# The running sums of an SSD layer: products on the matrix engine, or rows read back by DMA and masked on GpSimd

## The diff under test

Instead of four matmuls for each chunk, the running sums are transposed once, evacuated by ScalarE, and stored to DRAM. For each group and chunk a DMA reads back eight rows of 128 sums, broadcast to all 128 partitions, into one of two buffers `sums`. GpSimd masks a buffer in place with two `affine_select` of 128 x 512. ScalarE takes the exponential from there. The preparation of the masks, `cumB` and the selectors goes. Four orders change: TensorE does `next_part(i)` of a state step first and `y_diag(0)` already ahead of the last step; ScalarE does `conv_lat(G, 1)` and a weight split behind the squares of chunk 1; the loads of `Y1raw` of the last projection are issued one product earlier; the first half of the context split of layer 1 comes ahead of the last `out_added` of layer 0. The core of the diff:

```diff
+        sums = sbuf(s, "sums", [P, 2, DIRS * GH * P])
+        arrived = sbuf(s, "arrived", [P, 2])
...
+        def sums_load(g, c):
+            if not (isinstance(g, int) and g == 0 and c < 2):
+                sp.wait_ge(s_decays, LT * g + c - 1)
+            rows = io["sum_spill"][c].rearrange("(d n) l -> d n l", d=DIRS)[:, ds(GH * g, GH)].rearrange("d n l -> d (n l)")
+            sp.dma_start(sums[:, c % 2, :].rearrange("p (d x) -> p d x", d=DIRS), rows.partition_broadcast(P)).then_inc(s_x_or_sums_loaded[c % 2], 16)
+
         def group_loads(g, last):
             for c in range(2 if last else 6):
+                sums_load(g - 1, 2 + c) if c < 2 else None
+                if c == 2 or last and c == 1:
+                    if last:
+                        tile_load(6 * g + 4 + c, (4 + c) % 3)
+                    sums_load(g, 0)
+                    sums_load(g, 1)
+                    if last:
+                        continue
                 tile_load(6 * g + 4 + c, (4 + c) % 3)
...
-        group_loads(0, False)
+        for c in range(6):
+            if c == 4:
+                sp.wait_ge(s_sum_rows, 2)
+                sp.dma_start(io["sum_spill"].rearrange("c r l -> r c l"),
+                             sum_rows.rearrange("r (c l) -> r c l", c=LT)).then_inc(s_sum_rows, 16)
+            if c == 5:
+                sp.wait_ge(s_sum_rows, 18)
+                sums_load(0, 0)
+                sums_load(0, 1)
+            tile_load(4 + c, (4 + c) % 3)
...
+        sums_load(SSM_GROUPS - 1, 2)
+        sums_load(SSM_GROUPS - 1, 3)
...
         def decays(g, c):
-            act.wait_ge(s_log_decays, LT * g + c + 1)
+            act.wait_ge(s_sums_masked, LT * g + c + 1)
             if c:
                 act.wait_ge(s_decays_summed, LT * g + c)
             for d in range(DIRS):
                 for h in range(GH):
                     x = slice((d * GH + h) * P, (d * GH + h + 1) * P)
-                    last = A_.activation(E[:, x], psT[:, x], ACT.Exp, bias=GP[:, R_LOG + c, d, h:h + 1])
+                    last = A_.activation(E[:, x], sums[:, c % 2, x], ACT.Exp, bias=GP[:, R_LOG + c, d, h:h + 1])
             last.then_inc(s_decays, 1)
...
-            if 1 <= k < HEADS - 1:
+            if 1 <= k < FILL1:
                 y1_load(k + 1)
+            elif FILL1 <= k < HEADS - 2:
+                y1_load(k + 2)
...
-                if c == 1 and not last:
-                    conv_lat(G, 1)
-                    ssm_hi(2 * g + 3, 0, 0)
...
                 squares(g, c)
+                if c == 1 and not last:
+                    conv_lat(G, 1)
+                    ssm_hi(2 * g + 3, 0, 0)
                 y_norm(g, c)
...
-            out_added(0, t, X1, Yo)
+            if t < TT - 1:
+                out_added(0, t, X1, Yo)
+        h1_ctx_split(0)
+        out_added(0, TT - 1, X1, Yo)
...
+        def sums_masked(g, c):
+            pool.wait_ge(s_x_or_sums_loaded[c % 2], X_LOADED + 16 * (2 * g + c // 2 + 1))
+            G_.tensor_tensor(arrived[:, c % 2:c % 2 + 1], half[:, 0:1], half[:, 1:2], ALU.add)
+            for d in range(DIRS):
+                sign = 1 - 2 * d
+                x = sums[:, c % 2, d * GH * P:(d + 1) * GH * P].rearrange("p (h l) -> p h l", h=GH)
+                last = G_.affine_select(out=x, in_=x, compare_op=ALU.is_ge, fill=masked, base=0, pattern=[[0, GH], [sign, P]],
+                                        channel_multiplier=-sign)
+            last.then_inc(s_sums_masked, 1)
+
+        def ssd(g, first, last):
             pool.wait_ge(s_group_columns, g + 1)
             pool.wait_ge(s_tokens_out, 3 * g + 2)
             weighted(g, 0)
             weighted(g, 1)
+            if first:
+                sums_masked(g, 0)
             weighted(g, 2)
             weighted(g, 3)
             weighted(g, 4)
+            if first:
+                sums_masked(g, 1)
             for i in range(1, STEPS):
                 state_lo(g, i)
+                if i == 2:
+                    sums_masked(g, 2)
             for c in range(LT):
                 n = LT * g + c
                 if c == 0:
                     times_d(g, 0)
                 if c < LT - 1:
                     times_d(g, c + 1)
+                if c == 0:
+                    sums_masked(g, 3)
                 pool.wait_ge(s_y_squares, n + 1)
                 G_.tensor_tensor(yvv[:, 0:1], yss[:, 0:1], tiny[:], ALU.add).then_inc(s_y_variance, 1)
                 pool.wait_ge(s_y_variance, n + 1)
                 inv_sqrt(yrs[:, 0:1], yvv[:, 0:1], 1, s_y_rstd)
+            if not last:
+                sums_masked(g + 1, 0)
+                sums_masked(g + 1, 1)
...
         def tokens(g, i):
             pe.wait_ge(s_conv_done, 4 * g + i + 1)
-            if i:
+            if i or not isinstance(g, int):
                 pe.wait_ge(s_tokens_out, 3 * g + i)
+            if i == 0 and not isinstance(g, int):
+                pe.wait_ge(s_b_tokens_lo, g)
...
-            def log_decays(c):
-
-                if c == 0:
-                    pe.wait_ge(s_sum_rows, 5)
-                    pe.wait_ge(s_b_tokens_lo, g + 1)
-                    pe.wait_ge(s_group_columns, g + 1)
-                else:
-                    pe.wait_ge(s_decays, LT * g + c)
-                for d in range(DIRS):
-                    bank = psT[:, d * 512:(d + 1) * 512]
-                    PE_.matmul(bank, identr[:], negr[:, d, :].unsqueeze(1).broadcast_to([P, GH, P]), start=True,
-                               stop=False, skip_group_check=True)
-                    last = PE_.matmul(bank, gsel[:, d:d + 1].broadcast_to([P, P]), cumB[:, c].rearrange("p h l -> p (h l)"),
-                                      start=False, stop=True, skip_group_check=True)
-                last.then_inc(s_log_decays, 1)
...
-            log_decays(0)
+            pe.wait_ge(s_sum_rows, 2)
...
-                    log_decays(1)
-                if i == STEPS - 1:
+                next_part(i)
+                if i == STEPS - 2:
                     pe.wait_ge(s_tokens_lo, g + 1)
                     y_diag(0)
...
-                if c < LT - 2:
-                    log_decays(c + 2)
```

More of the change, by code:

```diff
@@ L224, in build @@
         Hhi = sbuf(s, "Hhi", [P, LT, DIRS, GW], f32r)
-        cumT = Hhi[:, 0].rearrange("p d x -> p (d x)")
         Hlo = sbuf(s, "Hlo", [P, LT, DIRS, GW], f32r)
         Wm = sbuf(s, "Wm", [P, GH * P])
+        sum_rows = Wm[0:2 * SSM_HEADS, :]
         Mf = sbuf(s, "Mf", [P, GH * P])
@@ L252, in build @@
     s_small_loaded = sem("small_loaded")
-    s_x_loaded = [sem(f"x_loaded{t}") for t in range(TT // 2)]
+    s_x_or_sums_loaded = [sem(f"x_or_sums_loaded{t}") for t in range(TT // 2)]
     s_raw_weights_loaded = [sem(f"raw_weights_loaded{i}") for i in range(NR)]
@@ L307, in build @@
     USES_SSM = [n + 2 * KT // NR for n in USES_OUT0]
-    TRI_STEPS = 11
+    TRI_STEPS = 5
+    X_LOADED = 32
     Q_OUT1 = W_OUT1 - W_SSM
@@ L367, in build @@
                                     sem("state_lo"))
-    s_log_decays, s_decays, s_decays_summed, s_cb_decayed, s_cb_decayed_hi, s_cb_decayed_lo = (sem("log_decays"), sem("decays"), sem("decays_summed"),
+    s_sums_masked, s_decays, s_decays_summed, s_cb_decayed, s_cb_decayed_hi, s_cb_decayed_lo = (sem("sums_masked"), sem("decays"), sem("decays_summed"),
                                              sem("cb_decayed"), sem("cb_decayed_hi"), sem("cb_decayed_lo"))
@@ L416, in x_load @@
         def x_load(t):
-            sp.dma_start(X0[:, t, :], io["xc"][t]).then_inc(s_x_loaded[t // 2], 16)
+            sp.dma_start(X0[:, t, :], io["xc"][t]).then_inc(s_x_or_sums_loaded[t // 2], 16)
         for k in range(3):
@@ L632, in _ @@
         for t in range(TT):
-            act.wait_ge(s_x_loaded[t // 2], 32)
+            act.wait_ge(s_x_or_sums_loaded[t // 2], 32)
             A_.activation((hhi, hlo)[t % 2][:, t - t % 2:t - t % 2 + 2, 0:512], X0[:, t, :].rearrange("p (a b) -> p a b", a=2),
@@ L1107, in ssd @@
                 conv_tanh(G, 3)
+            if last:
+                y1_load(FILL1 + 1)
             y_out(g, LT - 1)
@@ L1113, in _ @@
         act.wait_ge(s_sum_rows, 1)
-        A_.activation(cumT[0:H2_, :], psC[0:H2_, :], ACT.Copy).then_inc(s_sum_rows, 1)
+        A_.activation(sum_rows, psC[0:H2_, :], ACT.Copy).then_inc(s_sum_rows, 1)
         with act.Fori(0, SSM_GROUPS - 1) as g:
@@ L1444, in norm_variance, with h1_ctx_split @@
             V_.tensor_scalar(vvar[:, 2, t0:t1], ssq[:, 0, t0:t1], 1.0 / D_MODEL, EPS, ALU.mult, ALU.add).then_inc(s_variance, 1)
+        def h1_ctx_split(half):
+            k = slice(half * KT // 2, (half + 1) * KT // 2)
+            dve.wait_ge(s_h_scaled, KT + half + 1)
+            V_.tensor_copy(h1hi[:, k, 0:CTX], HSc[:, k, :]).then_inc(s_h_hi, 1)
+            dve.wait_ge(s_h_hi, KT + half + 1)
+            V_.tensor_tensor(h1lo[:, k, 0:CTX], HSc[:, k, :], f(h1hi[:, k, 0:CTX]), ALU.subtract).then_inc(s_h_lo, 1)
         out_first_half(0, Yo)
@@ L1476, in ssm_weight_lo @@
```

(27 more changed lines are left out.)

## The program it belongs to

```python
acum = jnp.cumsum(ac, axis=1)                       # a = dt * A
seg = acum[:, :, None, :] - acum[:, None, :, :]
Lm = jnp.exp(jnp.where(tri[None, :, :, None], seg, -jnp.inf)).reshape(b, Q, Q, G, R)
CB = jnp.einsum('blgn,bsgn->bgls', Cc, Bc)
y_diag = jnp.einsum('bgls,blsgr,bsgrp->blgrp', CB, Lm, xg)
y_off = jnp.einsum('blgn,bgrpn->blgrp', Cc, hg) * jnp.exp(acum).reshape(b, Q, G, R)[..., None]
h_new = jnp.exp(acum[:, -1])[:, :, None, None] * h + jnp.einsum('bsgn,bsgr,bsgrp->bgrpn', Bc, w_end, xg).reshape(b, H, P, N)
```

## Baseline

| what | value |
|---|---|
| time, median of 3 runs | 1475.6 us (1474.73 to 1477.79) |
| profiled execution: its own time | 1470.52 us |
| its span in the profile | 1468.8 us |
| mean granted TensorE clock | 0.978 of full |
| TensorE busy | 1361.4 us (93%) |
| VectorE, ScalarE, GpSimd busy | 938.0 (64%), 765.8 (52%), 383.8 us (26%) |
| TensorE's share of the chain that ended last | 68% |
| groups 0 to 7 of the SSD layer | from about 866 to 1350 us |
| TensorE in front of layer 1, waiting for `h1lo` of VectorE (line 1484) | 5.7 us, once |
| TensorE in 1300 to 1410 us, waiting for `Y1parts` of VectorE | 5.9 us, 4 times |
| TensorE busy in 1349 to 1400 us | 39.88 of 51 us |

### Profiler output for the unedited kernel

One profiled execution on the slowest core, in us unless ns is written; L12 is line 12 of the kernel. 1 busy time (PEld: TensorE's weight loads), 2 busy tenths in 40 slices (PEclk: granted clock), 3 DMA queues, 4 the chain that ended last, 5 costly groups with the idle time before them and its releaser, 6 DMA issues.

```text
span 1468.8 us, 23021 instructions
## 1 busy us (share of the span) xinstructions
PE 1361.4 (93%) x8248; PEld 1195.8 (81%) x8248; DVE 938.0 (64%) x1641; ACT 765.8 (52%) x1566; POOL 383.8 (26%) x355
## 2 busy tenths in 40 slices
PE   4999899999999999979997989999999999997797
PEld 4888898798889888868886788988889898886585
DVE  4596666556665656654306788788788877878322
ACT  4432556555555655543316555665756566665331
POOL 0000012112112111202323243424243351434243
PEclk9899999999999999999999999999999999998898
DMA  9254112211112211125403111111111121211531
GB/s 367 90 183 151 44 55 78 76 61 54 54 54 71 90 54 54 55 88 181 169 29 128 40 44 51 64 57 57 48 56 67 43 71 43 71 72 37 207 115 58
DMA packets 37957, 124.41 MB, mean 85 GB/s; under 512 B 5392, under 2 KB 5648, under 8 KB 37904
## 3 DMA queue, kind: packets, MB, share of 16 engines
q1 hardware_dynamic: 33296, 113.21, 22.2%
q10 hardware_dynamic: 4608, 10.49, 2.2%
HBM read 109.00 MB, written 14.68 MB: 84 GB/s over the span
## 4 chain that ended last, share of the span: by engine, by line
PE 68%; DVE 11%; ACT 10%; issue 5%; POOL 2%; DMA 2%; SPq 1%; ACTq 0%; DVEq 0%; POOLq 0%
PE psL L1917 13%; PE psL L2224 7%; PE psS L1902 6%; PE psS L1904 5%; PE psS L1903 5%; PE psC L1917 5%; PE psC L2224 2%; PE psV L1902 2%; PE psT L2063 2%; PE psV L1904 2%; PE psV L1903 2%; ACT X L994 2%; PE psL L1902 2%; PE psL L1904 2%; PE psL L1903 2%
## 5 line engine op out<-in xcount | busy, mean ns | idle before, releaser
L1760 POOL TENSOR_TENSOR wlo<-wraw,whi 128x1024 fp32r<-128x1024 f32 x63 | 151.0, 2396 | 472.8 <-ACT whi L627 398.9
L1917 PE MATMUL psL<-hhi,whi 128*128 128x512 f32 x304 | 123.4, 406 | 0.0
L1917 PE MATMUL psL<-hlo,whi 128*128 128x512 f32 x304 | 122.7, 404 | 0.0
L1917 PE MATMUL psL<-hhi,wlo 128*128 128x512 f32 x304 | 120.5, 397 | 0.0
L2224 PE MATMUL psL<-h1hi,whi 128*128 128x512 f32 x256 | 102.3, 400 | 0.4 <-DVE X L1498 0.4
L2224 PE MATMUL psL<-h1lo,whi 128*128 128x512 f32 x256 | 101.1, 395 | 0.0
L2224 PE MATMUL psL<-h1hi,wlo 128*128 128x512 f32 x256 | 101.1, 395 | 0.0
L1335 DVE TENSOR_REDUCE smax<-psS 128x1 f32<-128x256 f32 (+3 forms) x96 | 68.0, 709 | 50.3 <-PE psS L1904 50.3
L1366 DVE TENSOR_TENSOR PTlo<-psT,PThi 128x256 fp32r<-128x256 f32 (+3 forms) x96 | 68.2, 710 | 48.3 <-ACT PThi L785 47.1
L1880 POOL TENSOR_TENSOR xw<-xt,GP 128x256 f32<-128x256 f32 x80 | 66.8, 862 | 99.3 <-DVE GP L1624 54.9
L627 ACT ACTIVATE whi<-wraw 128x1024 fp32r<-128x1024 f32 x54 | 56.6, 1051 | 63.4 <-PE psV L1904 62.8
(11 more groups left out here) (435 smaller groups left out, 4499.3 us busy)
## 6 DMA issues: line engine op xcount, KB each, us to landing
wraw<-in_w_ssm SPq DMA_DIRECT2D x48, 512.0 KB, 3.2
wraw<-in_w_in SPq DMA_DIRECT2D x40, 512.0 KB, 4.1
wraw<-in_w_out SPq DMA_DIRECT2D x32, 512.0 KB, 4.1
ada<-in_w_ada SPq DMA_DIRECT2D x16, 512.0 KB, 14.4
wraw<-in_w_ada_late SPq DMA_DIRECT2D x16, 512.0 KB, 4.6
X<-in_xc SPq DMA_DIRECT2D x12, 512.0 KB, 9.9
y_spill<-Yst SPq DMA_DIRECT2D x16, 384.0 KB, 2.5
X<-y_spill ACTq DMA_DIRECT2D x16, 384.0 KB, 3.2
```

The costliest lines, as they stand in the source:

```text
L1760: G_.tensor_tensor(wlo[:, par], wraw[:, slot], f(whi[:, par]), ALU.subtract).then_inc(s_weight_lo, 1)
L1917: last = PE_.matmul(out, a, b, start=i == 0 and not shared, stop=i == 3 * KT - 1, skip_group_check=True)
```

## On the chip

Change in run time: -0.38%.

The changed kernel takes 1469.9 us (median of 20 runs, 1464.6 to 1472.7) against 1475.5 us before (20 runs): ratio 0.9962, 95% interval 0.9950 to 0.9975. It is faster by 5.7 us where 25 us were forecast.

A forecast was written before the change was run, and what follows sets the result against it. TensorE was taken to set the pace in the SSD groups. Savings of 26 + 1 + 5 + 6 us less costs of 11 and 2 us made 25 us less: 1451 us predicted, range 1438 to 1465 us.

The forecast's parts named there:

- what leaves TensorE's stream shortens the groups: SSD groups, TensorE: sixteen 512-column matmuls leaving each group save 3.7 us, 26 us over the loop's seven groups.
- Masks on GpSimd: Each group: eight masks of about 1.4 us, 11 us, mostly hidden; delayed `Hlo` adds 1.5 us wait per group, 11 us.
- The earlier `y_diag(0)`: State steps on TensorE: fills the wait for `hcur`; with the later `conv_lat`, 5 us of 12 us gained.
- a gain of 1 us: Group 7, with no next projection to place: 1 us counted of the 3.7 us of matmuls leaving it.
- The later `conv_lat`: SSD groups: fills TensorE's wait for `ynm`; with the earlier `y_diag(0)`, 5 us of 12 us gained.
- First group: First SSD group: the store and first reads of the sums cost it 2 us.
- Context split and loads of `Y1raw`: Both moved earlier: each returns 3 us, of waits of 5.7 and 5.9 us.
- The strongest way to the other side: GpSimd masks or broadcast reads twice as long: `Hlo`, `yrs` 5 us late per group, about 1484 us; slower overall given 0.04.

## Afterwards

### Why the prediction was wrong

**The step that failed: "what leaves TensorE's stream shortens the groups", 26 us for the products.** It rested on the row that TensorE waited only some 12 us in 454. With the four matmuls of each chunk taken away from the kernel before, and nothing put in their place, the time fell by 2.4 us (ratio 0.9984, 0.9968 to 1.0000), and a group of 64.13 us by 1.04 us where 3.5 us of matmuls had left (sixteen of 0.23 us went, and four of 0.06 us came). In the changed kernel the products are gone too, and with the orders put back as they were it took 1474.8 us, no less than before. This is the main cause: the products were hidden work, put where the other engines' results were not ready. TensorE was full, but only just: from the end of z to the first `y_off`, 1.86 us of matmuls left, and the stretch took 20.72 us before and 20.78 us after. Waits for SiLU(z), a weight split, the state `hcur` and its low part `Hlo`, 2.41 us in all, stood there in the third group after, and one of 1.02 us before. A second, smaller price may lie in TensorE's clock: the kernels without the products ran at a mean granted clock of 0.975 to 0.978 in their timed runs, those with them at 0.978 to 0.984. What this costs was not measured by itself.

It could have been seen in the trace before. GpSimd's last `Hlo` of the third group, in its timeline (start us, duration us):

```profile
1015.15 0.74 POOL L1886 TENSOR_TENSOR Hlo<-hcur,Hhi 128x256 fp32r<-128x256 f32 x1 [0.72 <-ACT Hhi L1060]
1015.85 0.74 POOL L1887 TENSOR_TENSOR Hlo<-hcur,Hhi 128x256 fp32r<-128x256 f32 x1
```

It ended at 1016.59 us, and TensorE began the `y_off` that needs it at 1016.73 us. No wait is shown, and there were 0.14 us to gain. A row without a wait says that the operand was ready, not how long it had been.

**What sets the pace instead.** More than one chain of nearly equal length. With two of VectorE's weight splits narrowed by some 2 us a group, a group lost 0.6 us in both kernels; with ScalarE's exponentials shortened by 0.76 us a chunk, it lost 0.77 us in the changed kernel. The end of the stretch shows how the engines hand over. ScalarE in the changed kernel, third group:

```profile
1014.35 0.42 ACT L1083 ACTIVATE Hhi<-hcur 128x256 fp32r<-128x256 f32 x1 [3.05 <-DVE hcur L1671]
1014.67 0.40 ACT L1084 ACTIVATE Hhi<-hcur 128x256 fp32r<-128x256 f32 x1
1014.98 2.44 ACT L1016 ACTIVATE X<-sums,GP 128x128 f32<-128x128 f32 x8
1017.33 0.40 ACT L1083 ACTIVATE Hhi<-hcur 128x256 fp32r<-128x256 f32 x1
1017.64 0.40 ACT L1084 ACTIVATE Hhi<-hcur 128x256 fp32r<-128x256 f32 x1
```

And GpSimd behind it:

```profile
1013.60 1.22 POOL L1866 TENSOR_SCALAR_AFFINE_SELECT sums<-sums 128x512 f32<-128x512 f32 x2
1015.16 1.27 POOL L1920 TENSOR_TENSOR Hlo<-hcur,Hhi 128x256 fp32r<-128x256 f32 x1 [0.34 <-ACT Hhi L1084]
1016.38 0.74 POOL L1921 TENSOR_TENSOR Hlo<-hcur,Hhi 128x256 fp32r<-128x256 f32 x1
1018.12 0.72 POOL L1920 TENSOR_TENSOR Hlo<-hcur,Hhi 128x256 fp32r<-128x256 f32 x1 [0.98 <-ACT Hhi L1084]
1018.80 0.73 POOL L1921 TENSOR_TENSOR Hlo<-hcur,Hhi 128x256 fp32r<-128x256 f32 x1
```

The eight exponentials of chunk 1 stand between the last two state parts; then come the last `Hhi`, the last `Hlo`, and `y_off` at 1019.68 us. GpSimd idled 0.34 and 0.98 us before the `Hlo`: the mask is not what it waited for. Which chain would hold the rest of the stretch, were both shortened at once, was not tried and stays open.

**Masks on GpSimd, predicted at 1.4 us each and 1.5 us of new wait a group at `Hlo`.** Mis-sized: they took 0.64 us in the median and 0.87 in the mean, and without them a group lost 0.38 us, none of it at `Hlo`: the stretch up to the first `y_off` kept its length, and it was the waits for `Mlo`, the low part of the decayed C B product of chunk 1, that went (4.1 us in seven groups). The wait for `Hlo` that did appear (8.4 us in seven groups) is TensorE coming sooner, as it stayed with the masks gone (8.9 us).

**The earlier `y_diag(0)`, predicted to fill the wait for `hcur`.** In the loop it gave nothing, as the stretch kept its 20.8 us. In group 7, which has no projection to place, it waited 2.9 us for `Mlo` ahead of the last state step, and then took 2.55 us, at half clock. The prediction gave group 7 a gain of 1 us, and it took 6.0 us more (with the products alone taken away from the kernel before it took 37.5 us against 37.2, so nothing was gained there); with this one product put back behind the step the kernel took 1463.4 us (ratio 0.9918, 0.9892 to 0.9944), 6.5 us less than the changed kernel. It is the largest single loss of the change. It is not all of group 7's: in the profiled execution with this product put back the group still took 42.1 us, part of it at half clock, and 40.6 us with all four orders put back. Neither the missing products (37.5 us) nor the masks (43.8 us without them) explain that rest; it stays open.

**The later `conv_lat`, counted with `y_diag(0)` at 5 us in all.** Right in kind and too small: it gave 1.35 us in each group of the loop, some 9 us, between the `y_off` of chunks 2 and 3, where a wait of 1.1 us for the normalized result `ynm` of chunk 1 went. Without any of the four orders the kernel took 1474.8 us (ratio 1.0009, 0.9991 to 1.0026), no faster than before; as the other order within the loop gave nothing, the gain there is put down to this one, though it was not run alone. The two kernels lie 6.9 us apart by their ratios. In their profiled executions groups 0 to 6 took 449.2 us without the orders and 442.7 with them, and group 7 took 40.6 and 43.2 us.

**First group, predicted at 2 us.** About right: 2.7 us, from 63.8 to 66.5 us, and 1.5 us in another execution with the same instructions in this group (65.3 us). GpSimd waited for the first read with the second half of its weighted tokens behind it:

```profile
871.74 0.19 POOL L1862 TENSOR_TENSOR arrived<-half 128x1 f32<-128x1 f32 x1 [5.83 <-DMA sums<-sum_spill]
```

**Context split and loads of `Y1raw`, 3 us each.** The waits for `h1lo`, what the context split makes, were 5.7 us once and are 4.2 and 1.5 us now, so nothing of it was gained there. Those for `Y1parts`, what is made of the loaded `Y1raw`, were 5.9 us and are 5.3; the stretch behind the last `y_off` was 2.1 us shorter in the profile, but with the products alone taken away from the kernel before, and the old load order, it took 100.2 us, so no gain of this order is shown either. Neither was tried alone.

The strongest way to the other side, `Hlo` and `yrs` 5 us late in each group, did not occur. Its 1484 us is not worked out: 5 us of new wait in each of seven groups in place of the 1.5 us counted would have given about 1475 us, neither a gain nor a loss.

### What to carry to other kernels

An engine that is busy and hardly waits is not thereby the pace: before work on it is priced, compare when each operand got ready with when it was used, since margins of 0.1 us mean that another chain is as long. Where fill work is removed or an operation is moved ahead of a serial step, look at the iteration that has no fill, here the last group; a move that is neutral in seven groups cost 6 us in the eighth. It can pay more to move side work of an engine from ahead of a result that others wait for into the time in which that engine waits itself: here `conv_lat`, put between the squares and the norm, gained 1.35 us a group, and the removal of 3.5 us of matmuls gained 1.04 us.

### What the runs showed of the hardware

ScalarE read SBUF more slowly than PSUM in short instructions. Eight exponentials of 128 x 128 took 2.44 us from SBUF. The same eight from PSUM, in the kernel before, took 2.16 us:

```profile
1012.30 2.16 ACT L994 ACTIVATE X<-psT,GP 128x128 f32<-128x128 f32 x8
```

That is 0.035 us for each of 256, or 0.28 us a chunk, on the path in chunk 1. The Trainium skill, "Perfetto Trace Analysis", section "Optimizing Scalar/DVE Operations", states a fixed cost of about 93 ns for ScalarE on SBUF and about 51 ns on PSUM, 42 ns apart; the trace agrees in direction and nearly in size, with 35 ns. With an eighth of the columns eight took 1.68 us from SBUF and 1.42 us from PSUM, so most of a short exponential is not its columns, and the difference stays at 33 ns.

VectorE and GpSimd lengthened each other's instructions of two SBUF inputs. `hdec` in the changed kernel's VectorE timeline took 1.22 us once and 0.68 us three microseconds later:

```profile
1012.37 1.22 DVE L1662 TENSOR_TENSOR hdec<-hcur,GP 128x512 f32<-128x512 f32 x1
...
1015.15 0.68 DVE L1662 TENSOR_TENSOR hdec<-hcur,GP 128x512 f32<-128x512 f32 x1
```

Both ran beside an `Hlo` of GpSimd. The second time it was GpSimd's that took long: 1.27 us from 1015.16 us, as shown above, against 0.72 us for the same form at 1018.12 us. The Trainium skill, "GPSIMD Engine Reference", in the table of the engine's properties, gives the SBUF interfaces as shared with VectorE, with contention where a VectorE instruction has two SBUF inputs; the trace agrees. Both durations of `hdec` occur in the kernel before too (1.23 and 0.68 us), so the masks did not bring them.

TensorE's clock fell to half (1.2 GHz) in group 7 after TensorE had waited in its state steps: 0.50 of full from 1320 to 1335 us in the changed kernel, where `y_diag(0)` took 2.55 us instead of the 1.26 us of the loop; mean 0.80 from 1310 to 1325 us and 0.50 from 1344 to 1362 us in the kernel with `y_diag(0)` put back, against 0.99 in the loop of the changed kernel. Here the waits of the serial tail were paid a second time, in the matmuls behind them.
